# Even mixer: running sums of the pooling and of the layer norm on GpSimd instead of VectorE

## Chip, core and metric

The kernel runs on one core of a Trainium2 chip. The metric is the device time of one execution in microseconds. A core has TensorE (matmuls), VectorE, ScalarE, GpSimd and SyncE, each with its own queue of instructions, which run in program order and wait on semaphores; SBUF is the on-chip memory of 128 partitions, PSUM the banks that matmuls write.

## What is computed

The trunk of a decoder in fp32 (an even mixer, cross attention, an odd mixer, cross attention, a last norm), for a prompt of 1024 rows and eight samples of 8 rows, 1024 wide; both go through the kernel together as 1088 (padded to 1092) columns. The part that the change touches is the even mixer, cut to what matters:

```python
def multiscale_pool_minus_self(u_full, start_pos):      # windows 2, 4, 8, 16 for four channel groups
    ...
    for g, w in enumerate(POOL_WINDOWS):
        cnt = jnp.minimum(pos + 1, w).astype(jnp.float32)
        outs.append((hi[:, :, g] - lo) / cnt[None, :, None])      # sum of the last w rows / count
    return mean - uf[:, POOL_HIST:]

def even_mixer(h, hist_pool, hist_conv, start_pos, w_in, pool_w, pool_scale, conv_w, conv_b, ln_g, ln_b, w_out):
    a_in, a_gate, b_val, b_glu, b_gate = split(h @ w_in)          # 1024 channels each
    a = multiscale_pool_minus_self(concat(hist_pool, a_in), start_pos)
    a = (a grouped @ pool_w) * pool_scale * silu(a_gate)
    v = b_val * sigmoid(b_glu)
    c = causal_dwconv(concat(hist_conv, v), conv_w) + conv_b      # width 31
    c = silu(layernorm(c, ln_g, ln_b)) * silu(b_gate)             # mean and variance over 1024 channels
    return concat(a, c) @ w_out
```

The change touches nothing behind the even mixer.

## The kernel before

Everything is kept with channels on the partitions and rows along the free dimension. Each matmul with fp32 precision is three passes: a weight is split into a high half (`w_hi`) and a low half (`w_lo`, raw minus high), and so is the activation (`h_hi`, `h_lo`; `y_hi`, `y_lo`; `e_Mh`, `e_Ml`). Weights come in units of 128x512: SyncE loads a unit into one of 2 raw buffers, in the even mixer ScalarE makes the high half (`high`, L200) and GpSimd the low half (`low_all`, L207), into 4 split buffers. In this stage that is all that GpSimd does, in the order of the units. A raw buffer is free again when its low half is made.

`even_plan` writes the order of TensorE's tiles out. The 1024 channels are 8 blocks of 128; blocks come in four pairs (g), block j is `2 * g` or `2 * g + 1`. A block has four input tiles of 12 us each (two units): glu, val, ain (the pooling's input) and agate. Between the two blocks of a pair, from the second pair on, stand eight output tiles `outa` of the pair before (3 us, half a unit each); behind a pair its two `pool` tiles. After the eighth block follow the first bgate tiles, the two `sum` tiles of the layer norm (the ones-matmul over `e_S1`, `e_S2`, both 128x1092) and the last output tiles. Results alternate between two groups of PSUM banks; a tile may start when its group has been read (`freed`).

Per block, VectorE's order (function `vector`) is: `value(j)` (L968, val times sigmoid of glu, from PSUM), taps 0 to 7 of the convolution (`conv`, L984 and L988; a tap is `e_C += tap * e_V shifted`, 128x1024, with two SBUF inputs), `pooling(j)`, two taps, `pooled_low` (L1054), the convolution of the samples (L1003, L1005), further taps, among which stand the adds of eight output tiles to the residual (L1074, even blocks from 2 on) or the gating of two pool tiles (`ya`, L1063, odd blocks), the rest of the 31 taps, and `add_stats(j)`: `e_S1 += e_C` (L1019), `e_S2 += square` (L1021). The square is ScalarE's (L834), into the tile `e_P`, which the pooling, the samples' convolution and the gating share.

`pooling(j)` makes the window sum by doubling: level 1 adds neighbours of `e_A` into `e_P` (L1031), each further level adds `e_P` to itself, shifted by 2, 4, 8 (L1038); the same on the samples in rows of 23 (L1035, L1039). The window is `2 << j // 2`, so there are 1 level in blocks 0 and 1, up to 4 in blocks 6 and 7. Then it divides and subtracts: `w - 1` instructions of one column (L1043), one of the rest (L1047), one for the samples (L1049), whose end frees ScalarE's `pooled_high` (`e_Mh`). On ScalarE the agate tile is read from PSUM after that.

Of the kernel before, what the change touches and what calls it, by code (L numbers as in the profile page):

```python
# [37 lines left out]
HPOOL = 15  # L38
# [6 lines left out]
RAW, SPLIT = 2, 4  # L45
# [107 lines left out]
class Gemm:  # L153
# [45 lines left out]
            act.wait_ge(self.half, 2 * (u - SPLIT) + 2)  # L199
        c.nc.scalar.activation(c.Wh[:, u % SPLIT, :], c.Wraw[:, u % RAW, :], ACT.Copy).then_inc(self.w_hi, 1)  # L200

    def low_all(self, pool, units):

        c = self.c
        for u in range(units):
            pool.wait_ge(self.w_hi, u + 1)
            c.nc.gpsimd.tensor_tensor(c.Wl[:, u % SPLIT, :], c.Wraw[:, u % RAW, :], c.Wh[:, u % SPLIT, :].bitcast(F32),  # L207
                                      ALU.subtract).then_inc(self.w_split, 1)

    def in_tile(self, pe, u, slot, b, freed):  # L210

# [434 lines left out]
def stage_even(c, sem, G, norm, memory):  # L646
# [10 lines left out]
    UNITS = u  # L657
# [8 lines left out]
    TAPS = CONV + SIDE_OPS  # L666
# [35 lines left out]
    def wait_read(e, tile):  # L702

        e.wait_ge(freed(tile), number[tile] // 2 + 1)
# [38 lines left out]
                    sp.dma_start(CB[:, n % 2, :], scratch[n]).then_inc(c_in[n % 2], 16)  # L743

    def gpsimd(pool):
        G.low_all(pool, UNITS)
        norm.gpsimd(pool, 0, G, UNITS)

    def tensor(pe):
# [201 lines left out]
    def vector(dve):  # L951
        v = nc.vector
        sums = [0]

        def next_level(instruction, of=None):

            instruction.then_inc(level, 1)
            sums[0] += 1
            dve.wait_ge(level, sums[0])

        def value(j):

# [44 lines left out]
            dve.wait_ge(cv, done + 4)  # L1007
            v.tensor_scalar(side, side, c.prm[:, j, ROW_CONV_B:ROW_CONV_B + 1], None, ALU.add).then_inc(cv, 1)

        def add_stats(j):  # L1010
            dve.wait_ge(cv, TAPS * (j + 1))
            C = CB[:, j % 2, :]
            if j == 0:
                v.tensor_copy(S1[:, :], C).then_inc(stats, 1)
                dve.wait_ge(squared, 1)
                v.tensor_copy(PT[:, 0:1], PT[:, TA:TA + 1]).then_inc(stats, 2)
            else:
                dve.wait_ge(stats, 3 * j)
                v.tensor_tensor(S1[:, :], S1[:, :], C, ALU.add).then_inc(stats, 1)  # L1019
                dve.wait_ge(squared, j + 1)  # L1020
                v.tensor_tensor(S2[:, :], S2[:, :], PT[:, :], ALU.add).then_inc(stats, 2)  # L1021

        def pooling(j):

            w = 2 << j // 2
            wait_read(dve, ("ain", j))
            dve.wait_ge(hist_copied, 2 * j + 2)
            v.tensor_copy(AS[:, :, HPOOL:HPOOL + TS], A[:, HPOOL + T:HPOOL + TA].rearrange("p (b t) -> p b t", b=NB)
                          ).then_inc(as_new, 1)
            n = HPOOL + T  # L1030
            next_level(v.tensor_tensor(PT[:, 0:n - 1], A[:, 0:n - 1], A[:, 1:n], ALU.add))  # L1031
            dve.wait_ge(as_new, j + 1)
            dve.wait_ge(vs_new, j + 1)
            m = HPOOL + TS
            next_level(v.tensor_tensor(AT[:, :, 0:m - 1], AS[:, :, 0:m - 1], AS[:, :, 1:m], ALU.add))  # L1035
            n, m, s = n - 1, m - 1, 2
            while s < w:
                next_level(v.tensor_tensor(PT[:, 0:n - s], PT[:, 0:n - s], PT[:, s:n], ALU.add))  # L1038
                next_level(v.tensor_tensor(AT[:, :, 0:m - s], AT[:, :, 0:m - s], AT[:, :, s:m], ALU.add))  # L1039
                n, m, s = n - s, m - s, 2 * s  # L1040
# [40 lines left out]
        for g in range(4):  # L1081
            for e in range(2):
# [1009 lines left out]
```

## Time and profile before

| | us |
|---|---|
| median of 3 runs | 2694.54 (2691.12 to 6006.32) |
| the profiled execution | 2689.38 |
| its span, first to last instruction | 2687.6 |
| busy in the span: PE / PEld | 2484.9 / 2386.6 |
| DVE / ACT / POOL | 1312.9 / 504.2 / 1086.7 |

PE is TensorE's matmuls, PEld its weight loads, DVE is VectorE, ACT ScalarE and POOL GpSimd. Busy times of one engine do not overlap, those of different engines do. A line such as L988 is the line of the kernel that issued the instruction. "Idle before" is time in which the engine did nothing, with what ended it.

### The profile page before, as it was taken

To read this page: it belongs to the slowest core of one execution; us is meant where nothing else is said; L and a number is where in the kernel's file an instruction comes from. 1 tells how busy PE (TensorE), PEld (TensorE's weight loads), DVE (VectorE), ACT (ScalarE), POOL (GpSimd) and SP (SyncE) were. 2 spreads that over 40 slices of the span, in tenths; PEclk is the share of its full clock that TensorE was granted. 3 is DMA by queue.
4 is the path that set the end of the run, shared out by engine and by line. 5 is a ranking of instruction groups with operands and counts; after the bars stand their busy time and mean duration, and the time that the engine had idled before them with its cause. 6 is when DMAs were issued, how large, how long until landed. Compare 5 with 4: busy or idle time off the path is not lost.

```text
span 2687.6 us, 37527 instructions
## 1 busy us (share of the span) xinstructions
PE 2484.9 (92%) x14988; PEld 2386.6 (89%) x14988; DVE 1312.9 (49%) x1302; ACT 504.2 (19%) x922; POOL 1086.7 (40%) x735
## 2 busy tenths in 40 slices
PE   6988998897998799998999999999999997899997
PEld 5988888897998778997999999999999997798896
DVE  4899999998545332225433333343323335223223
ACT  4221222212223122114100000000000003202215
POOL 4222222222223724545644444444444446443453
PEclk8989999998999899999999999999999998899999
DMA  3111111111121213313111111111111111313332
GB/s 104 46 50 51 50 58 54 48 50 60 56 68 55 88 55 118 121 54 99 56 44 44 43 43 43 47 43 43 43 43 43 43 43 32 118 52 98 117 113 78
DMA packets 224156, 169.06 MB, mean 63 GB/s; under 512 B 10762, under 2 KB 219154, under 8 KB 224066
## 3 DMA queue, kind: packets, MB, share of 16 engines
q1 hardware_dynamic: 214080, 157.11, 19.2%
q10 hardware_dynamic: 9986, 10.68, 1.2%
q8 instruction: 66, 1.08, 0.2%
q14 instruction: 24, 0.20, 0.0%
HBM read 152.81 MB, written 14.93 MB: 62 GB/s over the span
## 4 chain that ended last, share of the span: by engine, by line
PE 64%; DVE 6%; POOL 5%; ACT 2%; issue 1%; DMA 1%; POOLq 0%; SPq 0%; ACTq 0%; DVEq 0%
PE PS L258 53%; PE PS L1301 2%; PE PS L1347 2%; PE PS L1386 2%; POOL norm_ACC L323 2%; POOL w_hi L178 1%; POOL w_lo L181 1%; DVE e_C L988 1%; PE PS L1355 1%; ACT a_E L1509 1%; PE PS L1326 1%; DVE a_st L1571 1%; PE PS L1961 0%; DVE y_lo L1603 0%; ACT y_hi L1530 0%
## 5 line engine op out<-in xcount | busy, mean ns | idle before, releaser
L178 POOL TENSOR_TENSOR w_hi<-w_raw,ones 128x512 fp32r<-128x512 f32 x288 | 395.3, 1372 | 904.7 <-PE PS L258 795.6
L258 PE MATMUL PS<-h_hi,w_hi 128*128 128x364 f32 x2880 | 646.0, 333 | 30.1 <-DVE e_P L1063 17.9
L258 PE MATMUL PS<-h_hi,w_lo 128*128 128x364 f32 x2880 | 641.3, 331 | 0.0
L258 PE MATMUL PS<-h_lo,w_hi 128*128 128x364 f32 x2880 | 640.1, 331 | 0.0
L258 PEld LDWEIGHTS PS<-h_hi,w_hi 128*128 128x128 f32 x2880 | 502.3, 190 | 35.1 <-DVE e_P L1063 19.1
L258 PEld LDWEIGHTS PS<-h_hi,w_lo 128*128 128x128 f32 x2880 | 505.2, 190 | 0.0
L258 PEld LDWEIGHTS PS<-h_lo,w_hi 128*128 128x128 f32 x2880 | 504.0, 189 | 0.0
L207 POOL TENSOR_TENSOR w_lo<-w_raw,w_hi 128x512 fp32r<-128x512 f32 x116 | 191.2, 1663 | 611.3 <-ACT w_hi L200 611.3
L181 POOL TENSOR_TENSOR w_lo<-w_raw,w_hi 128x512 fp32r<-128x512 f32 x288 | 402.2, 1397 | 22.6
L988 DVE SCALAR_TENSOR_TENSOR e_C<-e_V,prm,e_C 128x1024 f32<-128x1024 f32 x240 | 343.9, 1433 | 7.1
L258 PE MATMUL PS<-y_hi,w_hi 128*128 128x364 f32 x1152 | 263.2, 337 | 57.6 <-DVE x_res L1074 12.7
L258 PEld LDWEIGHTS PS<-y_hi,w_hi 128*128 128x128 f32 x1152 | 201.1, 193 | 67.7 <-issue 35.8
L258 PE MATMUL PS<-y_lo,w_hi 128*128 128x364 f32 x1152 | 259.2, 334 | 0.0
L258 PE MATMUL PS<-y_hi,w_lo 128*128 128x364 f32 x1152 | 258.9, 334 | 0.0
L258 PEld LDWEIGHTS PS<-y_hi,w_lo 128*128 128x128 f32 x1152 | 205.1, 192 | 0.0
L258 PEld LDWEIGHTS PS<-y_lo,w_hi 128*128 128x128 f32 x1152 | 204.4, 192 | 0.0
L1609 DVE TENSOR_TENSOR x_res<-PS,x_res 128x1092 f32<-128x1092 f32 x64 | 82.8, 1295 | 99.8 <-PE PS L258 99.8
L1563 DVE SCALAR_TENSOR_TENSOR a_Q<-PS,r_rows 128x1092 f32<-128x1092 f32 x16 | 20.7, 1294 | 209.3 <-PE PS L258 209.3
L1883 DVE TENSOR_TENSOR x_res<-PS,x_res 128x1092 f32<-128x1092 f32 x64 | 82.8, 1293 | 81.3 <-PE PS L258 80.4
L1074 DVE TENSOR_TENSOR x_res<-PS,x_res 128x1092 f32<-128x1092 f32 x64 | 82.3, 1292 | 50.2 <-PE PS L258 50.0
L1866 DVE TENSOR_TENSOR odd_CV<-PS,odd_CV 128x1092 f32<-128x1092 f32 x16 | 20.7, 1296 | 168.6 <-PE PS L258 168.6
L1838 DVE TENSOR_TENSOR odd_U<-PS,odd_XV 128x1092 f32<-128x1092 f32 x16 | 20.7, 1296 | 167.9 <-PE PS L258 167.8
(213 smaller groups left out, 2254.2 us busy)
## 6 DMA issues: line engine op xcount, KB each, us to landing
w_raw<-in_w_in_odd SPq DMA_DIRECT2D x128, 256.0 KB, 2.8
w_raw<-in_w_in_even SPq DMA_DIRECT2D x80, 256.0 KB, 3.0
a_KV<-in_cache_mem_k SPq DMA_DIRECT2D x64, 256.0 KB, 4.8
a_KV<-in_cache_mem_v SPq DMA_DIRECT2D x64, 256.0 KB, 4.5
w_raw<-in_w_out_even SPq DMA_DIRECT2D x32, 256.0 KB, 2.9
w_raw<-in_w_k SPq DMA_DIRECT2D x32, 256.0 KB, 2.8
w_raw<-in_w_v SPq DMA_DIRECT2D x32, 256.0 KB, 2.9
w_raw<-in_w_q SPq DMA_DIRECT2D x32, 256.0 KB, 2.7
```

Of the source, the lines that this page charges most:

```text
L178: c.nc.gpsimd.tensor_tensor(by_128(c.Wh[:, s, :]), by_128(c.Wraw[:, s % RAW, :]), ones, ALU.mult).then_inc(self.w_hi, 1)
L181: c.nc.gpsimd.tensor_tensor(c.Wl[:, s, :], c.Wraw[:, s % RAW, :], c.Wh[:, s, :].bitcast(F32), ALU.subtract).then_inc(self.w_split, 1)
L207: c.nc.gpsimd.tensor_tensor(c.Wl[:, u % SPLIT, :], c.Wraw[:, u % RAW, :], c.Wh[:, u % SPLIT, :].bitcast(F32), ALU.subtract).then_inc(self. ...
L258: mm = pe.matmul(ps[:, q, 0:PART], w, a[:, q * PART:(q + 1) * PART], start=first and n == 0, stop=last and n == 2)
L323: c.nc.gpsimd.tensor_tensor(c.norm_ACC[:, :], c.norm_SQ[:, 0, :] if k == 1 else c.norm_ACC[:, :], c.norm_SQ[:, k % 2, :], ALU.add).then_in ...
L988: v.scalar_tensor_tensor(CB[:, j % 2, 0:T], V[:, n:n + T], tap, CB[:, j % 2, 0:T], ALU.mult, ALU.add).then_inc(cv, 1)
L1074: v.tensor_tensor(parts(c.X[:, k, :]), bank(tile), parts(c.X[:, k, :]), ALU.add).then_inc(freed(tile), 1)
L1301: mm = pe.matmul(out[:, a, :], m[:, k, a * P:(a + 1) * P], x[:, s, cols], start=k == 0 and i == 0 and (a == 0 or not shared), stop=k == KD ...
L1347: mm = pe.matmul(c.PS[:, t % 2, 0:MEM], Q[:, d, t * P:(t + 1) * P], KT[:, d, :], start=d == 0, stop=d == 1)
L1386: pe.matmul(group(c, d)[:, q, 0:hi - lo], VN[:, a, d * P:(d + 1) * P], PT[:, a, lo:hi], start=a == 0, stop=a == 1)
L1609: v.tensor_tensor(parts(c.X[:, k, :]), group(c, k % 2)[:, :, 0:PART], parts(c.X[:, k, :]), ALU.add).then_inc(G.freed[k % 2], 1)
L1883: v.tensor_tensor(parts(c.X[:, k, :]), group(c, k % 2)[:, :, 0:PART], parts(c.X[:, k, :]), ALU.add).then_inc(G.freed[k % 2], 1)
```

## The change

GpSimd takes over the level sums of `pooling` with the copy of the sample rows (`window_sums`), and `add_stats`. Its order is now written out: all low halves up to those of agate j, then `add_stats(j - 1)`, then `window_sums(j)`; the last `add_stats` stands behind the low halves of the last `outa` tiles. VectorE waits for the levels and makes the means; the semaphore of the levels is split in two (`level` of GpSimd, `mean` of VectorE). In block 0, `e_S1` is written by a GpSimd copy.

```diff
-    def low_all(self, pool, units):
+    def low_one(self, pool, u):
         c = self.c
-        for u in range(units):
-            ...
+        pool.wait_ge(self.w_hi, u + 1)
+        c.nc.gpsimd.tensor_tensor(c.Wl[:, u % SPLIT, :], c.Wraw[:, u % RAW, :], c.Wh[:, u % SPLIT, :].bitcast(F32),
+                                  ALU.subtract).then_inc(self.w_split, 1)
...
     def gpsimd(pool):
-        G.low_all(pool, UNITS)
+        def lows_up_to(tile):
+            for u in range(made[0], last_unit[tile] + 1):
+                G.low_one(pool, u)
+            made[0] = last_unit[tile] + 1
+
+        def add_stats(j):
+            pool.wait_ge(cv, TAPS * (j + 1))
+            C = CB[:, j % 2, :]
+            if j == 0:
+                pool.wait_ge(squared, 1)
+                nc.gpsimd.tensor_copy(S1[:, :], C).then_inc(stats, 3)
+            else:
+                pool.wait_ge(stats, 3 * j)
+                tt(S1[:, :], S1[:, :], C, ALU.add).then_inc(stats, 1)
+                pool.wait_ge(squared, j + 1)
+                tt(S2[:, :], S2[:, :], PT[:, :], ALU.add).then_inc(stats, 2)
+
+        def window_sums(j):
+            ...
+            wait_read(pool, ("ain", j))
+            pool.wait_ge(hist_copied, 2 * j + 2)
+            if j:
+                pool.wait_ge(m_done, j)
+            nc.gpsimd.tensor_copy(AS[:, :, HPOOL:HPOOL + TS], A[...]).then_inc(as_new, 1)
+            pool.wait_ge(init, 4)
+            if j:
+                pool.wait_ge(stats, 3 * j)
+                pool.wait_ge(cv, TAPS * j)
+                pool.wait_ge(y_lo, j // 2 * 2)
+            n = HPOOL + T
+            next_level(tt(PT[:, 0:n - 1], A[:, 0:n - 1], A[:, 1:n], ALU.add))
+            ...
+            next_level(tt(AT[:, :, 0:m - 1], AS[:, :, 0:m - 1], AS[:, :, 1:m], ALU.add))
+            n, m, s = n - 1, m - 1, 2
+            while s < w:
+                next_level(tt(PT[:, 0:n - s], PT[:, 0:n - s], PT[:, s:n], ALU.add))
+                next_level(tt(AT[:, :, 0:m - s], AT[:, :, 0:m - s], AT[:, :, s:m], ALU.add))
+                n, m, s = n - s, m - s, 2 * s
+
+        for j in range(KD):
+            lows_up_to(("agate", j))
+            if j:
+                add_stats(j - 1)
+            window_sums(j)
+        lows_up_to(("outa", 3, KD - 1))
+        add_stats(KD - 1)
+        lows_up_to(order[-1])
         norm.gpsimd(pool, 0, G, UNITS)
...
-        def add_stats(j):
-            ...
         def pooling(j):
             w = 2 << j // 2
-            ...
+            levels = sum(2 * (i // 2 + 1) for i in range(j + 1))
+            dve.wait_ge(level, levels)
             for t in range(w - 1):
                 i = 16 - w + t
                 v.scalar_tensor_tensor(PT[:, t:t + 1], PT[:, i:i + 1], 1.0 / (t + 1), A[:, HPOOL + t:HPOOL + t + 1],
-                                       ALU.mult, ALU.subtract).then_inc(level, 1)
+                                       ALU.mult, ALU.subtract).then_inc(mean, 1)
...
                 conv(j, at, CONV)
-                add_stats(j)
```

## Rows read from the trace of the kernel before

**Rows 1.** Windows by stage: start:end, length, busy us of PE, PEld, DVE, ACT, POOL, clock.

```profile
76.70:654.10 577.40, 514.47 (x2944) 508.28 (x2942) 545.01 (x484) 134.15 (x220) 146.91 (x84) 0.94 0.17 52
654.10:889.50 235.40, 208.81 (x1216) 204.03 (x1216) 128.84 (x93) 70.81 (x84) 67.54 (x40) 0.96 0.18 59
```

**Rows 2.** Waits from 76.7 to 654.1: total us, times, longest.

```profile
DVE e_V L968 <- PE PS L258: 31.8, 4, 26.0
```

**Rows 3.** Timeline of VectorE in block 3: start us, us, instruction, idle before.

```profile
274.30 1.30 DVE L1019 TENSOR_TENSOR e_S<-e_S,e_C 128x1092 f32<-128x1092 f32 x1
278.31 2.15 DVE L1021 TENSOR_TENSOR e_S<-e_S,e_P 128x1092 f32<-128x1092 f32 x1 [2.71 <-ACT e_P L834]
282.66 1.30 DVE L968 TENSOR_TENSOR e_V<-PS,e_SG 128x1092 f32<-128x1092 f32 x1 [2.20 <-PE PS L258]
...
285.13 11.03 DVE L988 SCALAR_TENSOR_TENSOR e_C<-e_V,prm,e_C 128x1024 f32<-128x1024 f32 x7
...
301.41 0.30 DVE L1043 SCALAR_TENSOR_TENSOR e_P<-e_P,e_A 128x1 f32<-128x1 f32 x3
...
303.00 0.23 DVE L1049 SCALAR_TENSOR_TENSOR e_P<-e_SG,e_AS 128x64 f32<-128x64 f32 x1
```

**Rows 4.** Groups of VectorE by form, 76.7 to 654.1: busy us, mean ns, idle.

```profile
L1021 DVE TENSOR_TENSOR e_S<-e_S,e_P 128x1092 f32<-128x1092 f32 x7 | 12.7, 1812 | 9.9 <-ACT e_P L834 9.9
...
L1019 DVE TENSOR_TENSOR e_S<-e_S,e_C 128x1092 f32<-128x1092 f32 x7 | 10.0, 1431 | 0.2
L1031 DVE TENSOR_TENSOR e_P<-e_A 128x1038 f32<-128x1038 f32 x8 | 9.9, 1233 | 0.0
```

**Rows 5.** Timeline of VectorE from block 4's value to block 5's.

```profile
348.48 1.29 DVE L1019 TENSOR_TENSOR e_S<-e_S,e_C 128x1092 f32<-128x1092 f32 x1
...
351.31 1.29 DVE L968 TENSOR_TENSOR e_V<-PS,e_SG 128x1092 f32<-128x1092 f32 x1
...
353.77 12.87 DVE L988 SCALAR_TENSOR_TENSOR e_C<-e_V,prm,e_C 128x1024 f32<-128x1024 f32 x7
...
373.39 0.23 DVE L1049 SCALAR_TENSOR_TENSOR e_P<-e_SG,e_AS 128x64 f32<-128x64 f32 x1
...
429.65 1.29 DVE L968 TENSOR_TENSOR e_V<-PS,e_SG 128x1092 f32<-128x1092 f32 x1 [2.21 <-PE PS L258]
```

**Rows 6.** GpSimd instructions by line: ns shortest, median, longest, then starts.

```profile
L181 POOL TENSOR_TENSOR w_lo<-w_raw,w_hi x288: 1262/1289/2430, 862.1 to 2627.7; 128x512 fp32r<-128x512 f32 x144
...
L323 POOL TENSOR_TENSOR norm_ACC<-norm_ACC,norm_SQ x24: 2481/2549/3597, 871.6 to 2663.8; 128x1092 f32<-128x1092 f32 x24
```

**Rows 7.** VectorE instructions by line: ns shortest, median, longest, then starts.

```profile
L988 DVE SCALAR_TENSOR_TENSOR e_C<-e_V,prm,e_C x240: 1269/1285/2320, 80.0 to 648.3; 128x1024 f32<-128x1024 f32 x120
...
L315 DVE SCALAR_TENSOR_TENSOR h_lo<-x_res,prm,h_hi x24: 1340/2383/3698, 861.8 to 2275.8; 128x1092 fp32r<-128x1092 f32 x24
```

**Rows 8.** Timeline of GpSimd in block 3.

```profile
285.23 4.57 POOL L207 TENSOR_TENSOR w_lo<-w_raw,w_hi 128x512 fp32r<-128x512 f32 x2 [5.93 <-ACT w_hi L200]
296.39 3.52 POOL L207 TENSOR_TENSOR w_lo<-w_raw,w_hi 128x512 fp32r<-128x512 f32 x2 [6.59 <-ACT w_hi L200]
```

**Rows 9.** Timeline of ScalarE at the start of block 4.

```profile
350.15 0.27 ACT L840 ACTIVATE e_AS<-PS 128x120 f32<-128x120 f32 x1
```

**Rows 10.** The values and the last means by line: ns, first and last start.

```profile
L968 DVE TENSOR_TENSOR e_V<-PS,e_SG x8: 1289/1295/1296, 76.7 to 580.7; 128x1092 f32<-128x1092 f32 x8
...
L1049 DVE SCALAR_TENSOR_TENSOR e_P<-e_SG,e_AS x8: 226/226/228, 96.8 to 604.9; 128x64 f32<-128x64 f32 x8
```

**Rows 11.** Timeline of GpSimd in block 0.

```profile
92.21 3.28 POOL L207 TENSOR_TENSOR w_lo<-w_raw,w_hi 128x512 fp32r<-128x512 f32 x2 [6.22 <-ACT w_hi L200]
```

**Rows 12.** Timeline of GpSimd at the end of block 7.

```profile
648.44 4.49 POOL L207 TENSOR_TENSOR w_lo<-w_raw,w_hi 128x512 fp32r<-128x512 f32 x2 [7.92 <-ACT w_hi L200]
```

**Rows 13.** Timeline of TensorE behind a pause, block 2.

```profile
237.12 1.25 PE L258 MATMUL PS<-y_hi,w_hi 128*128 128x364 f32 x3 [4.32 <-POOL w_lo L207]
...
246.97 0.66 PE L258 MATMUL PS<-y_hi,w_hi 128*128 128x364 f32 x3
```

More of the change, by code:

```diff
@@ L200, in high @@
         c.nc.scalar.activation(c.Wh[:, u % SPLIT, :], c.Wraw[:, u % RAW, :], ACT.Copy).then_inc(self.w_hi, 1)
-    def low_all(self, pool, units):
+    def low_one(self, pool, u):
         c = self.c
-        for u in range(units):
-            pool.wait_ge(self.w_hi, u + 1)
-            c.nc.gpsimd.tensor_tensor(c.Wl[:, u % SPLIT, :], c.Wraw[:, u % RAW, :], c.Wh[:, u % SPLIT, :].bitcast(F32),
-                                      ALU.subtract).then_inc(self.w_split, 1)
+        pool.wait_ge(self.w_hi, u + 1)
+        c.nc.gpsimd.tensor_tensor(c.Wl[:, u % SPLIT, :], c.Wraw[:, u % RAW, :], c.Wh[:, u % SPLIT, :].bitcast(F32),
+                                  ALU.subtract).then_inc(self.w_split, 1)
     def in_tile(self, pe, u, slot, b, freed):
@@ L690, in stage_even @@
     level, m_done, m_hi, m_lo, y_hi, y_lo = sem("e_level"), sem("e_m_done"), sem("e_m_hi"), sem("e_m_lo"), sem("e_y_hi"), sem("e_y_lo")
+    mean = sem("e_mean")
     init, ln_sum, ln_sq, ln_var, ln_std, ln_r = sem("e_init"), sem("e_ln_sum"), sem("e_ln_sq"), sem("e_ln_var"), sem("e_ln_std"), sem("e_ln_r")
@@ L745, in gpsimd @@
     def gpsimd(pool):
-        G.low_all(pool, UNITS)
+        tt = nc.gpsimd.tensor_tensor
+        made = [0]
+        levels = [0]
+        def lows_up_to(tile):
[13 more added lines that the diff above has]
+                tt(S2[:, :], S2[:, :], PT[:, :], ALU.add).then_inc(stats, 2)
@@ new lines, in window_sums, with next_level @@
+        def window_sums(j):
+            def next_level(instruction):
+                instruction.then_inc(level, 1)
+                levels[0] += 1
+                pool.wait_ge(level, levels[0])
+            w = 2 << j // 2
+            wait_read(pool, ("ain", j))
+            pool.wait_ge(hist_copied, 2 * j + 2)
+            if j:
+                pool.wait_ge(m_done, j)
+            nc.gpsimd.tensor_copy(AS[:, :, HPOOL:HPOOL + TS], A[:, HPOOL + T:HPOOL + TA].rearrange("p (b t) -> p b t", b=NB)
+                                  ).then_inc(as_new, 1)
+            pool.wait_ge(init, 4)
[5 more added lines that the diff above has]
+            next_level(tt(PT[:, 0:n - 1], A[:, 0:n - 1], A[:, 1:n], ALU.add))
+            pool.wait_ge(as_new, j + 1)
+            pool.wait_ge(vs_new, j + 1)
+            m = HPOOL + TS
+            next_level(tt(AT[:, :, 0:m - 1], AS[:, :, 0:m - 1], AS[:, :, 1:m], ALU.add))
[4 more added lines that the diff above has]
+                n, m, s = n - s, m - s, 2 * s
@@ L953, in vector, with next_mean @@
         sums = [0]
-        def next_level(instruction, of=None):
-            instruction.then_inc(level, 1)
+        def next_mean(instruction):
+            instruction.then_inc(mean, 1)
             sums[0] += 1
-            dve.wait_ge(level, sums[0])
+            dve.wait_ge(mean, sums[0])
         def value(j):
@@ L1008, in conv_samples @@
             v.tensor_scalar(side, side, c.prm[:, j, ROW_CONV_B:ROW_CONV_B + 1], None, ALU.add).then_inc(cv, 1)
-        def add_stats(j):
[L1011 to L1021, printed above, removed]
         def pooling(j):
             w = 2 << j // 2
[L1026 to L1040, printed above, removed]
+            levels = sum(2 * (i // 2 + 1) for i in range(j + 1))
+            dve.wait_ge(level, levels)
             for t in range(w - 1):
@@ L1043, in pooling @@
                 v.scalar_tensor_tensor(PT[:, t:t + 1], PT[:, i:i + 1], 1.0 / (t + 1), A[:, HPOOL + t:HPOOL + t + 1],
-                                       ALU.mult, ALU.subtract).then_inc(level, 1)
+                                       ALU.mult, ALU.subtract).then_inc(mean, 1)
                 sums[0] += 1
-            dve.wait_ge(level, sums[0])
-            next_level(v.scalar_tensor_tensor(PT[:, w - 1:T], PT[:, 15:16 - w + T], 1.0 / w, A[:, HPOOL + w - 1:HPOOL + T],
+            dve.wait_ge(mean, sums[0])
+            next_mean(v.scalar_tensor_tensor(PT[:, w - 1:T], PT[:, 15:16 - w + T], 1.0 / w, A[:, HPOOL + w - 1:HPOOL + T],
                                               ALU.mult, ALU.subtract))
```

## The prediction

> **What bounds the kernel now.** I read the windows by stage first, then the waits of the even mixer, then the timelines of single blocks, because a share of busy time does not say which wait ends last. From 76.7 to 654.1 us VectorE is busy 545.0 of 577.4 us and GpSimd 146.9; TensorE is busy 514.5 [rows 1]. After that VectorE is busy in 128.8 of 235.4 us and TensorE sets the pace [rows 1]. So the mixer's first 577 us are VectorE's, with one kind of exception: it waits 31.8 us for TensorE before the gated value, in four places, 26.0 of them before block 0 [rows 2]; the other three are the odd blocks 3, 5 and 7. In block 3 the taps of block 2 end at 274.3, the two sums take 1.30 and 2.15, and VectorE still waits 2.7 for the square and 2.2 for TensorE, up to 282.66 [rows 3]. TensorE is there working through eight output tiles, a glu tile and a val tile, and these hang on the pooling's end of the even block: from that end to the next value it is 56 us (373.62 to 429.65 in blocks 4 and 5 [rows 5], 56.8 and 55.9 in the two other pairs). Every other stretch is VectorE's own: value to pooling's end, and from there to the next value where the block is odd.
>
> **What leaves VectorE.** The level sums and the copy before them (8 first levels at 1233 ns, 12 further ones at 1226 to 1725, 18 small ones on the samples at 226 to 830, 8 copies at 191), the adds to S1 at 1431 and to S2 at 1812, and two copies in block 0: 63.0 us in all, of which three groups stand in [rows 4]. No more than that can be won. But the adds of even blocks stand before a wait for TensorE, and give nothing [rows 3]. Those of odd blocks stand before a value that is ready: 348.48 to 351.31, so 2.8 us go in each of blocks 1, 3 and 5 [rows 5], and 1.8 in block 0. Outside the pooling that is 3 x 2.8 + 1.8 = 10.3 us.
>
> **What GpSimd needs for the same work.** Alone, a 128x512 subtraction took it 1289 ns and a 128x1092 add 2549, at the shortest 2481 [rows 6]. I take 2.5 for 1092 columns and, on the line between, 2.4 for 1036 and 0.6 for 160 to 176. With a gap of 0.08 after each, one level costs 3.1 us where VectorE needs 1.6. A small one in rows of 23 is in no row of GpSimd; 0.4 to 1.0 is my bound for it, which over 20 levels is -4 to +8 us. I take 0.6, the line's value.
>
> **What it does to VectorE meanwhile** is the dearer part. A convolution tap takes 1285 ns, and up to 2320 when a low half runs on GpSimd: 1.03 us lost [rows 7]. The seven taps of block 3 took 11.03 us against 9.1 undisturbed, and the two low halves beside them 4.57 instead of 2.6; in block 4 it was 12.87, with four [rows 3, 5, 8]. So the two take turns: one tap, one GpSimd instruction. Beside 1092-column adds on GpSimd a VectorE instruction with two inputs in SBUF, 1.34 us at the shortest, took up to 3.70, so 2.36 is lost [rows 7]; taps too read two tiles of SBUF. The Trainium skill, page SBUF — State Buffer, section Who interferes with whom, says that a VectorE instruction with two SBUF inputs and a GpSimd instruction that reads SBUF exclude each other for the whole instruction. The trace agrees in kind, with 1.03 of 1.29 and 2.36 of 2.5 lost; by the page's whole length the sum below would be some 6 us higher.
>
> **The new chain, value to pooling's end.** GpSimd's order in a block becomes: two low halves, S1, S2, the copy, the levels. Take t = 0 at the value's start. The first tap starts at t = 2.5 [rows 3]. All seven taps interleave with GpSimd, whose first level can't end before them: 7 x 1.30 = 9.1, two low halves 2 x 1.0, two adds 2 x 2.36, the copy 0.1, the first level 2.25 and its sample part 0.25, and 0.25 for its end: 21.2 us. The pooling's input is there by t = 13.1, so nothing waits for it. Each further level runs beside an idle VectorE, 3.1. Then VectorE makes the means: 0.1 to hear of it, then 1.65, 1.8, 2.1 and 2.8 for windows 2, 4, 8 and 16, as now (301.41 to 303.23 in block 3 [rows 3]). Two low halves wait behind the levels and run just then, 2 x 1.0; today these stand at 296.39, inside VectorE's levels [rows 8]. In sum 28.2 for window 4, 31.6 for 8 and 35.3 for 16. In block 1 the first sum is a copy, whose GpSimd price no row shows; between VectorE's 0.7 and the add's 2.4 I take 1.2, nearer to the copy: 21.4. In blocks 1, 2, 4 and 6 the value comes right behind the taps' end at 348.43, and the first tap then waits for ScalarE's history copy, at present over at 350.42 [rows 9]: 0.5 more.
>
> Now, from the eight pairs of value's start and last mean's end (first 76.7 and 97.0, last 580.7 and 605.1 [rows 10]): 20.3, 18.6, 20.8, 20.6, 22.3, 22.5, 24.5 and 24.5. After: 23.3, 21.9, 28.7, 28.2, 32.1, 31.6, 35.8 and 35.3. (Block 0, where VectorE is idle anyway: low halves from 92.21 [rows 11], then undisturbed to 94.8, copy 0.3, one level 3.1, means 1.7, end at 99.9, 3.0 late.) The differences, 3.0, 3.3, 7.9, 7.6, 9.8, 9.1, 11.3 and 10.8, make 62.8 us.
>
> **The waits that are added.** On GpSimd the window sums wait for the last block's means and taps, over before the low halves, so at no cost. Behind the sums stand the next weights' low halves. TensorE has used its agate weights by t = 19.5 and idles until the sums and one low half are done. The output tile that then starts, some 2.5 us before the pooling's end, takes 3 us, 6 at the lower clock, and VectorE's first add is 9.8 behind that end: hidden; without that cover it would cost 3 to 6 us in three blocks. On VectorE the means wait for the levels; behind them are queued 23 taps, the samples' convolution and the gating of the pool tiles, and ScalarE's gate and TensorE's tiles wait for those. So the whole difference is passed on in odd blocks, and in even ones through the 56 us chain. No DMA is moved; SP's weight loads follow the low halves as before. At the end of block 7 the two sums now follow the low halves of 648.44: these to 652.0, then 2 x 2.5, 657.0, against 654.1 now, the end of the first window [rows 1, 12]: 2.9.
>
> **Sum:** 62.8 - 10.3 + 2.9 = +55.4 us on the profiled execution's 2689.4: 2744.8. The median of the runs shown is 2694.5, 0.2% above that execution, and by the same ratio I forecast **2750 us**, 2.1% slower, right at 2%, about what a measurement of this kernel can tell from no change. With the small ones at their bounds, block 1's copy at 0.7 or 2.4, and a missed turn now and then, its own range is 2735 to 2768.
>
> **Rivals.** *Not slower: GpSimd's adds do not exclude the taps.* Its chain would then be 7.1 (low halves as measured), 5.0, 0.3 and 3.1 a level; the differences would shrink to 1 to 6 us a block, 29 in all, so +21, and if the two low halves cost the means nothing, 16 less: 2700 to 2716. It decides if less than half a us is lost per add. The 3.70 speaks against it; that it was another instruction in another stage leaves it open. 0.12.
>
> *The even blocks' loss sinks into VectorE's idle time.* Without its sums VectorE is idle for 8.4 us at the end of blocks 2, 4 and 6 (274.3 to 282.66). If TensorE's glu and val tiles there did not hang on VectorE, 7.9 + 8.4 + 8.4 = 25 us would vanish: 2725. Against it: they stand behind eight output tiles whose banks VectorE frees. 0.10.
>
> *TensorE's clock.* Behind a pause of 4.3 us three matmuls take 1.25 us, at 1.2 GHz, for some 5 us; later 0.66, at 2.4 GHz [rows 13]. The new pauses are of 10 us and more, before each pair of pool or output tiles. If each of seven costs tiles on the path 2.5 to 5 us more, that is 17 to 35: about 2776. Against it: glu and val of even blocks have 4.8 us to spare. 0.15.
>
> That the change doesn't do what it says isn't open: GpSimd's order is written out.
>
> **Chances.** Forecast 0.63, rivals 0.12, 0.10 and 0.15. Of the forecast's share 0.38 lies above 2748, the 2%. With the clock's 0.15 that is 0.53 slower; 0.45 same; 0.02 faster, for something beyond the first rival. The range runs from the upper end of the first rival to beyond the clock's: 2712 to 2785.
>
> **What would show it.** Taps of 3.6 us beside S1 and S2; 12 us from a block's first low half to its first level; VectorE idle before the first mean, by nothing in block 1 and some 9 us in blocks 6 and 7; value to last mean at 28, 32 and 35 us; the 56 us chains unchanged; 8 us of idle time before the values of blocks 3, 5 and 7. Taps that stay at 1.3 beside an add, or an undisturbed add on GpSimd far from 2.5, would make it wrong.

## The result, and the profile after

The changed kernel takes 2724.55 us (median of 4 runs, 2720.89 to 2727.37) against 2694.72 for the kernel before (4 runs; one of them took 6006.32 us, which nothing on record explains, and without it the median is 2694.54). These medians differ by 29.8 us. The ratio on record is 1.0125, 95% interval [1.0111, 1.0139], that is 1.25% or some 34 us slower; against the later and more numerous runs of the kernel before, with medians from 2690.07 to 2692.87, it is 32 to 34. The forecast was 2750, the range 2712 to 2785. The profiled execution has a span of 2722.6 us, 35.0 more than before. Below, S1 and S2 are the adds to `e_S1` and `e_S2`, and a mean is one of VectorE's divide-and-subtract instructions.

The windows by stage (columns as in [rows 1]), the first from block 0's value to GpSimd's last add to S2:

```profile
76.30:688.10 611.80, 520.74 (x2944) 513.96 (x2941) 530.49 (x420) 134.08 (x220) 255.89 (x147) 0.92 0.16 49
688.10:925.00 236.90, 210.22 (x1216) 205.46 (x1216) 128.74 (x93) 70.85 (x84) 68.75 (x41) 0.95 0.18 58
```

The stage that the change touches is 34.4 us longer, 611.8 instead of 577.4 [rows 1], and what follows is 1.0 us longer (2034.5 against 2033.5 to the end of the span). VectorE is busy 530.5 us instead of 545.0, although 63.0 us of work left it: some 46 came back as longer instructions, 30.5 in the taps (343.9 us before, 374.4 now) and 14.7 in the means (20.6 and 35.3). GpSimd is busy 255.9 instead of 146.9. The waits of the same stretch (total us, times, longest):

```profile
DVE e_V L1028 <- PE PS L257: 51.5, 4, 26.3
...
PE PS L257 <- DVE e_Ml L1088: 30.8, 4, 11.9
DVE e_P L1077 <- POOL e_SG L796: 29.6, 6, 7.6
```

VectorE's wait for TensorE before the value is up from 31.8 [rows 2] to 51.5: three times 8.4, as forecast. New is its wait for GpSimd's levels, up to 7.6 us. TensorE's wait for the low half of the means is up from this in the kernel before:

```profile
PE PS L258 <- DVE e_Ml L1054: 10.7, 4, 4.3
```

How block 3 looks now, on VectorE (start, us, instruction, idle before) and on GpSimd:

```profile
285.86 1.29 DVE L1028 TENSOR_TENSOR e_V<-PS,e_SG 128x1092 f32<-128x1092 f32 x1 [8.40 <-PE PS L257]
...
288.32 17.19 DVE L1048 SCALAR_TENSOR_TENSOR e_C<-e_V,prm,e_C 128x1024 f32<-128x1024 f32 x7
307.85 1.42 DVE L1077 SCALAR_TENSOR_TENSOR e_P<-e_P,e_A 128x1 f32<-128x1 f32 x3 [2.34 <-POOL e_SG L796]
309.31 2.19 DVE L1081 SCALAR_TENSOR_TENSOR e_P<-e_P,e_A 128x1021 f32<-128x1021 f32 x1
311.53 0.23 DVE L1083 SCALAR_TENSOR_TENSOR e_P<-e_SG,e_AS 128x64 f32<-128x64 f32 x1
```

```profile
288.42 4.56 POOL L206 TENSOR_TENSOR w_lo<-w_raw,w_hi 128x512 fp32r<-128x512 f32 x2 [5.91 <-ACT w_hi L200]
292.95 3.52 POOL L764 TENSOR_TENSOR e_S<-e_S,e_C 128x1092 f32<-128x1092 f32 x1
296.42 3.53 POOL L766 TENSOR_TENSOR e_S<-e_S,e_P 128x1092 f32<-128x1092 f32 x1
299.90 1.25 POOL L780 COPY e_AS<-e_A 128x64 f32<-128x64 f32 x1
301.10 1.91 POOL L788 TENSOR_TENSOR e_P<-e_A 128x1038 f32<-128x1038 f32 x1
303.09 1.34 POOL L792 TENSOR_TENSOR e_SG<-e_AS 128x176 f32<-128x176 f32 x1
304.51 2.78 POOL L795 TENSOR_TENSOR e_P<-e_P 128x1036 f32<-128x1036 f32 x1
307.36 0.46 POOL L796 TENSOR_TENSOR e_SG<-e_SG 128x160 f32<-128x160 f32 x1
307.90 2.52 POOL L206 TENSOR_TENSOR w_lo<-w_raw,w_hi 128x512 fp32r<-128x512 f32 x2
```

The seven first taps take 17.19 us instead of 11.03 [rows 3]. In GpSimd's order stand two low halves, S1, S2, the copy, two levels with their sample parts, and two low halves. S1 and S2 are recorded with 3.5 us each, of which 1.0 is waiting for a tap to end; the tap behind each is recorded with 3.45. From value to last mean it is 285.86 to 311.76, 25.9 us, where it was 20.6. In block 7 VectorE waits longest:

```profile
631.72 3.31 DVE L1077 SCALAR_TENSOR_TENSOR e_P<-e_P,e_A 128x1 f32<-128x1 f32 x15 [7.64 <-POOL e_SG L796]
...
636.31 0.23 DVE L1083 SCALAR_TENSOR_TENSOR e_P<-e_SG,e_AS 128x64 f32<-128x64 f32 x1
```

The shortest, median and longest of single lines, in ns, with first and last start: the taps, the add to S1, the first level, its sample part:

```profile
L1048 DVE SCALAR_TENSOR_TENSOR e_C<-e_V,prm,e_C x240: 1269/1285/3453, 79.6 to 679.6; 128x1024 f32<-128x1024 f32 x120
...
L764 POOL TENSOR_TENSOR e_S<-e_S,e_C x7: 2479/3515/3531, 209.0 to 683.2; 128x1092 f32<-128x1092 f32 x7
...
L788 POOL TENSOR_TENSOR e_P<-e_A x8: 1911/1912/1917, 91.4 to 619.7; 128x1038 f32<-128x1038 f32 x8
...
L792 POOL TENSOR_TENSOR e_SG<-e_AS x8: 479/1341/1343, 93.4 to 621.7; 128x176 f32<-128x176 f32 x8
```

A tap takes up to 3453 ns, where it was 2320 [rows 7]; an add of 1092 columns takes 2479 with VectorE idle (the last one). The first level, 1038 columns, takes 1912, in all eight blocks, and this is one of the two terms that the prediction had most wrong: 2.4 had been read from a line through other adds.

### The profile page after: what moved, and what is told of

Its sections match the earlier page's. It is cut to its first block, busy times and chain, and to the rows that moved or that the text cites. A ratio compares the mean times of both kernels' runs of the same rounds, so it can differ in the third digit from the quotient of the medians.

```text
span 2722.6 us, 37548 instructions
## 1 busy us (share of the span) xinstructions
PE 2489.5 (91%) x14988; PEld 2390.5 (88%) x14988; DVE 1296.7 (48%) x1238; ACT 504.0 (19%) x922; POOL 1195.8 (44%) x798
## 4 chain that ended last, share of the span: by engine, by line
PE 65%; POOL 6%; DVE 5%; ACT 2%; issue 2%; DMA 1%; POOLq 0%; SPq 0%; ACTq 0%; DVEq 0%
PE PS L257 55%; PE PS L1380 2%; PE PS L1334 2%; PE PS L1419 2%; POOL norm_ACC L322 2%; POOL w_hi L178 1%; POOL w_lo L181 1%; PE PS L1388 1%; PE PS L1359 1%; ACT a_E L1542 1%; DVE a_st L1604 1%; POOL e_P L795 1%; PE PS L1994 0%; DVE y_lo L1636 0%; DVE x_res L1108 0%
## 5 line engine op out<-in xcount | busy, mean ns | idle before, releaser
L257 PE MATMUL PS<-h_hi,w_hi 128*128 128x364 f32 x2880 | 643.8, 332 | 22.4 <-DVE e_P L1097 10.6
L206 POOL TENSOR_TENSOR w_lo<-w_raw,w_hi 128x512 fp32r<-128x512 f32 x116 | 184.3, 1604 | 529.3 <-ACT w_hi L200 528.7
L181 POOL TENSOR_TENSOR w_lo<-w_raw,w_hi 128x512 fp32r<-128x512 f32 x288 | 402.1, 1396 | 22.6
L1048 DVE SCALAR_TENSOR_TENSOR e_C<-e_V,prm,e_C 128x1024 f32<-128x1024 f32 x240 | 374.4, 1560 | 7.1
L257 PEld LDWEIGHTS PS<-y_hi,w_hi 128*128 128x128 f32 x1152 | 203.5, 195 | 80.3 <-issue 48.1
L1871 DVE TENSOR_TENSOR odd_U<-PS,odd_XV 128x1092 f32<-128x1092 f32 x16 | 20.7, 1296 | 168.9 <-PE PS L257 168.8
```

The costliest lines, as they stand in the source:

```text
L181: c.nc.gpsimd.tensor_tensor(c.Wl[:, s, :], c.Wraw[:, s % RAW, :], c.Wh[:, s, :].bitcast(F32), ALU.subtract).then_inc(self.w_split, 1)
L257: mm = pe.matmul(ps[:, q, 0:PART], w, a[:, q * PART:(q + 1) * PART], start=first and n == 0, stop=last and n == 2)
L1048: v.scalar_tensor_tensor(CB[:, j % 2, 0:T], V[:, n:n + T], tap, CB[:, j % 2, 0:T], ALU.mult, ALU.add).then_inc(cv, 1)
```

## The experiments

Times are medians; ratios are against runs of the kernel before on the same chip. "Value to last mean" is the interval that the prediction sums over the blocks: before 20.3, 18.6, 20.8, 20.6, 22.3, 22.4, 24.5, 24.5 (174.0 in all); in the change 21.3, 19.9, 26.1, 25.9, 29.0, 28.7, 32.4, 32.1 (215.4).

**levels_only.** The window sums stay on GpSimd, the adds go back.

```diff
         for j in range(KD):
             lows_up_to(("agate", j))
-            if j:
-                add_stats(j - 1)
             window_sums(j)
-        add_stats(KD - 1)
...
                 conv(j, at, CONV)
+                add_stats(j)
```

The `add_stats` that comes back is VectorE's of before.

> Window sums on GpSimd as in the change, the sums S1 and S2 back on VectorE. Theory (turns: a GpSimd instruction that reads SBUF keeps out a two-input VectorE instruction, and each level is slower on GpSimd): the seven first taps are back to 11 to 13 us instead of 17.2, value to last mean 21.3, 19.6, 20.5, 22.5, 23.4, 25.2, 26.9, 28.7 for blocks 0 to 7, 14 us more than before in sum; about +12 us against the kernel before, a third of the change's +30 to 35. Rival (the handover and GpSimd's own slowness carry the loss, the taps' share is small): over +25 us, with intervals near those of the change.

2707.58 us, ratio 1.0051 [1.0034, 1.0068]: 14 to 15 us slower than before. The intervals: 21.3, 18.7, 20.9, 22.5, 24.0, 25.4, 26.9, 28.8, in sum 14.4 more, and each within 1 us of the theory's. The seven first taps are at 11.0 us in blocks 3, 5 and 7, as the theory had it, but at 14.4 to 14.6 in blocks 1, 2, 4 and 6, where the levels start beside them. GpSimd in block 3:

```profile
294.80 0.40 POOL L780 COPY e_AS<-e_A 128x64 f32<-128x64 f32 x1 [6.06 <-ACT e_A L883]
295.16 1.91 POOL L788 TENSOR_TENSOR e_P<-e_A 128x1038 f32<-128x1038 f32 x1
...
299.70 0.46 POOL L796 TENSOR_TENSOR e_SG<-e_SG 128x160 f32<-128x160 f32 x1
```

The levels begin only at 294.80, when the pooling's input arrives; the taps are nearly through by then, and from there on nothing that GpSimd does in this block is hidden.

**stats_only.** The adds stay on GpSimd, the window sums go back.

```diff
         for j in range(KD):
             lows_up_to(("agate", j))
             if j:
                 add_stats(j - 1)
-            window_sums(j)
...
         def pooling(j):
...
+            dve.wait_ge(stats, 3 * j)
...
+            next_level(v.tensor_tensor(PT[:, 0:n - 1], A[:, 0:n - 1], A[:, 1:n], ALU.add))
...
```

VectorE makes the copy ahead of the added wait (which block 0 does not have) and all levels behind it, as before.

> Only S1 and S2 on GpSimd, the window sums back on VectorE. Theory (turns): two taps of each block at 3.45 us, 2.17 lost for each, so value to last mean 4.3 us longer than before in blocks 2 to 7 and less in block 1, 28 in sum, less 12 for the sums that leave VectorE, and 3 more at the end of block 7: +18 to +20 us against the kernel before. It adds up with levels_only to the change. Rival (the adds fall into idle time or run beside the taps): 10 us faster than before.

2703.55 us, ratio 1.0045 [1.0027, 1.0062]: 11 to 12 us slower. Intervals 20.3, 19.6, 25.1, 24.8, 26.9, 26.6, 29.0, 28.7: 27.0 more than before, and with levels_only's 14.4 that makes the change's 41.4. The taps (ns, shortest, median, longest):

```profile
L1016 DVE SCALAR_TENSOR_TENSOR e_C<-e_V,prm,e_C x240: 1269/1285/3464, 80.2 to 660.4; 128x1024 f32<-128x1024 f32 x120
```

The total was forecast 6 to 8 us too high. Of this 3.2 us is in the stretches from last mean to next value, which shrink by 15.2 instead of 12: an odd block's by 3.4 to 3.6 (from 48.1 to 44.5 or 44.7), block 0's by 1.5, and two even ones' by 2.2 and 0.9. Another 1.0 is in the intervals, forecast at 28. The profiled execution is 14.0 us longer in its span than the one of before; the 2 to 3 us between that and the medians are within the spread of single executions.

**blank_stats.** GpSimd as busy as in the change, but without reading SBUF for the adds.

```diff
-                tt(S1[:, :], S1[:, :], C, ALU.add).then_inc(stats, 1)
+                for _ in range(2):
+                    nc.gpsimd.memset(S1[:, :], 0.0).then_inc(blank, 1)
...
+                nc.gpsimd.memset(S1[:, 0:1], 0.0).then_inc(stats, 1)
...
```

The lines left out wait for each memset to end. The add to S2 is replaced in the same way; block 0's copy stays.

> The change, with each add to S1 and S2 replaced by two GpSimd memsets of the same tile (about as long together) and a memset of one column: the layer norm's sums are left out, so its output is not the reference's. They write SBUF but do not read it. Theory (it is GpSimd's read of SBUF that keeps out a two-input VectorE instruction): no tap beside them is longer than 1.3 us, seven taps take 11 to 13 us, and the time is about +4 us against the kernel before, 30 below the change. Rival (any GpSimd instruction blocks, or GpSimd's occupied time alone makes the loss): at most 8 us below the change.

2704.47 us, ratio 1.0046 [1.0029, 1.0063], 20 us below the change. VectorE and GpSimd in block 3:

```profile
281.83 11.03 DVE L1057 SCALAR_TENSOR_TENSOR e_C<-e_V,prm,e_C 128x1024 f32<-128x1024 f32 x7
```

```profile
286.44 2.08 POOL L765 MEMSET e_S<- 128x1092 f32 x2
...
288.61 2.08 POOL L772 MEMSET e_S<- 128x1092 f32 x2
```

Seven taps in 11.03 us, with two low halves beside them and four memsets of 1.0 us that cost them nothing. So it is not that GpSimd is busy, it is that it reads SBUF. The expectation on the time failed: some 12 us slower than the kernel before instead of 4, and 20 below the change instead of 30. The intervals sum to 193.9, 5.5 more than levels_only's: the memsets take 4.4 us in GpSimd's order, so the levels follow late in blocks 2, 4 and 6 (4.3), and block 1 still has its copy (1.2). Another 2.2 stands at the end of block 7.

**half_stats.** The adds over half the columns.

```diff
-                tt(S1[:, :], S1[:, :], C, ALU.add).then_inc(stats, 1)
+                tt(S1[:, 0:TP // 2], S1[:, 0:TP // 2], CB[:, j % 2, 0:TP // 2], ALU.add).then_inc(stats, 1)
...
-                tt(S2[:, :], S2[:, :], PT[:, :], ALU.add).then_inc(stats, 2)
+                tt(S2[:, 0:TP // 2], S2[:, 0:TP // 2], PT[:, 0:TP // 2], ALU.add).then_inc(stats, 2)
```

> The change, with S1 and S2 added over the first 546 of 1092 columns only, so the layer norm's sums of the other columns are left out. Theory (a tap loses about the add's whole length, 1.1 instead of 2.17 us): value to last mean 2.1 us shorter than in the change in blocks 2 to 7, about 14 us less than the change in all. Rival (the price is a fixed turn per instruction): within 3 us of the change.

2705.46 us, ratio 1.0042 [1.0025, 1.0059], 19 us below the change. In block 3, the two taps beside the adds and the first add:

```profile
291.44 4.58 DVE L1048 SCALAR_TENSOR_TENSOR e_C<-e_V,prm,e_C 128x1024 f32<-128x1024 f32 x2
```

```profile
290.28 2.35 POOL L764 TENSOR_TENSOR e_S<-e_S,e_C 128x546 f32<-128x546 f32 x1
```

A tap beside an add took 2.27 us instead of 3.45, so it loses 0.98 to 546 columns and 2.17 to 1092: the loss grows with the length, and is no fixed price per instruction. The intervals of blocks 2 to 7 are 1.9 to 2.4 us shorter, 12.6 in all, and the end of block 7 is 2.5 shorter. The two profiled executions differ by 17.1 us; what is left of that and of the medians' 19 lies in stretches that vary from execution to execution.

**sum_behind.** S1 behind the next block's window sums.

```diff
             if j:
-                add_stats(j - 1)
+                add_squares(j - 1)
             window_sums(j)
+            if j:
+                add_sums(j - 1)
```

`add_squares` is the add to S2, `add_sums` that to S1.

> The change, with the add to S1 (and block 0's copy) moved behind the window sums of the next block; S2 has to stay ahead of them, since they overwrite the tile of the square. Theory (turns): one tap less at 3.45, 3.5 us less before the levels, but the add now stands where the means begin and blocks one of them for 2.2: value to last mean 1 to 1.5 us shorter than in the change in blocks 2 to 7, in all 6 to 10 us less than the change. Rival (what hurts is only the wait for the levels): 3.5 us a block, 20 and more less than the change.

2725.26 us, ratio 1.0117 [1.0097, 1.0136]: as the change. Neither theory had the number; the intervals (25.7, 26.4, 28.7, 29.4, 32.1, 32.7 for blocks 2 to 7) are 0.3 or 0.4 shorter in even blocks and 0.5 or 0.6 longer in odd ones. GpSimd and VectorE behind the levels of block 3:

```profile
305.31 2.54 POOL L768 TENSOR_TENSOR e_S<-e_S,e_C 128x1092 f32<-128x1092 f32 x1
307.81 3.49 POOL L206 TENSOR_TENSOR w_lo<-w_raw,w_hi 128x512 fp32r<-128x512 f32 x2
```

```profile
305.27 2.68 DVE L1083 SCALAR_TENSOR_TENSOR e_P<-e_P,e_A 128x1 f32<-128x1 f32 x3 [2.90 <-POOL e_SG L799]
...
310.21 1.17 DVE L1089 SCALAR_TENSOR_TENSOR e_P<-e_SG,e_AS 128x64 f32<-128x64 f32 x1
```

S1 and two low halves now fall on the means, and three of VectorE's instructions there lose 2.4, 1.0 and 0.9 us. And in odd blocks GpSimd's copy can't start before the pooling's input, 13.2 us behind the value where it was 14.0, so most of the 3.5 us ahead of it only became waiting. The moved add lost its tap and met a mean instead.

**shifts.** Why the first level takes 1.91 us.

```diff
-            next_level(tt(PT[:, 0:n - 1], A[:, 0:n - 1], A[:, 1:n], ALU.add))
+            shift = (1, 2, 3, 4, 6, 8, 16, 32)[j]
+            next_level(tt(PT[:, 0:n - 1], A[:, 0:n - 1], A[:, shift:shift + n - 1], ALU.add))
```

> The change, with the second input of the first level shifted by 1, 2, 3, 4, 6, 8, 16 and 32 columns in blocks 0 to 7 instead of by 1, so the window sums of blocks 1 to 7 are others. In the change a GpSimd add of 1038 to 1032 columns took 1.91 us where its inputs are 1, 2 or 4 columns apart, and 2.34 at 8 apart (1024 columns). Theory (the distance of the two inputs makes it): 1.91 up to 4, 2.37 from 8 on, 6 open. Rival (the width, or that the tile is its own output): 1.91 in all blocks.

One run, 2729.2 us. The first level of blocks 3, 4 and 5, with its two inputs 4, 6 and 8 columns apart:

```profile
298.37 1.91 POOL L789 TENSOR_TENSOR e_P<-e_A 128x1038 f32<-128x1038 f32 x1
...
370.04 2.02 POOL L789 TENSOR_TENSOR e_P<-e_A 128x1038 f32<-128x1038 f32 x1
...
457.14 2.42 POOL L789 TENSOR_TENSOR e_P<-e_A 128x1038 f32<-128x1038 f32 x1
```

The other five: 1.91 or 1.92 at shifts 1, 2 and 3, 2.42 and 2.41 at 16 and 32. Same tiles, same width: the distance makes it, up to 4 columns 1.91, 6 columns 2.02, and 2.42 at 8, 16 and 32. The intervals of blocks 5 to 7 are 0.5 longer than in the change, as the 0.5 of one level should give.

**copy_on_scalar.** Does each GpSimd instruction cost a tap?

```diff
-            nc.gpsimd.tensor_copy(AS[...], A[...]).then_inc(as_new, 1)
...
         def pool_tail(j):
-            act.wait_ge(as_new, j + 1)
+            wait_read(act, ("ain", j))
+            if j:
+                act.wait_ge(m_done, j)
+            s.activation(AS[...], A[...], ACT.Copy).then_inc(as_new, 1)
+            act.wait_ge(as_new, j + 1)
```

> The change, with the copy of the sample rows made by ScalarE, so that GpSimd's first level follows directly on its add to S2. In the change a tap went between S2 and the copy, and none between the copy (0.1 us of its own) and the first level; the prediction had counted one for each. Theory (one tap per GpSimd instruction, but the copy and the level pass on one turn): the tap now goes between S2 and the level, value to last mean as in the change within 0.3 us. Rival (the prediction's count: each of GpSimd's instructions costs a turn): 1.3 us a block, about 8 us less than the change.

2720.69 us, ratio 1.0104 [1.0088, 1.0119], and intervals 0.2 us shorter in each block: the theory. The rival's 1.3 us a block is not there; it is the intervals that decide, since the total, 3.9 us below the change, lies between the two. S2 and the first level in block 3:

```profile
295.18 3.52 POOL L766 TENSOR_TENSOR e_S<-e_S,e_P 128x1092 f32<-128x1092 f32 x1
299.04 2.52 POOL L786 TENSOR_TENSOR e_P<-e_A 128x1038 f32<-128x1038 f32 x1 [0.34 <-ACT e_AS L910]
```

Without the copy the level itself waits for the tap, 2.52 against 1.91. In the change the copy had waited for it (1.25 at 299.90), and the level got in right behind the copy, ahead of the tap that VectorE had ready at the same moment. One tap, not two, went between S2 and the level.

**held_lows, gate_lows.** Two edits to the kernel before that touch only the low halves: GpSimd held until VectorE's levels are made; and the low halves of agate made by VectorE.

```diff
+            pool.wait_ge(level, levels + 2 * n)
```

```diff
-                conv(j, 0, 8)
+                conv(j, 0, 2)
+                agate_lows(j)
+                conv(j, 2, 8)
```

The wait of held_lows stands behind the low halves of agate j in GpSimd's order. `agate_lows` makes the two subtractions of L207 on VectorE, and GpSimd waits for their `w_split`.

> The kernel before, with GpSimd held after the low halves of each agate tile until VectorE's levels of the block are made; nothing else moves. small_parts holds them in the same way, and its seven first taps in even blocks took 11.2 us instead of 12.9. Theory (a held low half only meets another two-input instruction of VectorE, later): value to last mean as before within 0.5 us, and no difference within 2 us. Rival (the hold is the larger part of what small_parts gained): 4 to 6 us faster than before.

> The kernel before, with the two low halves of each agate tile, which in every block stand beside taps, made by VectorE itself behind its second tap; GpSimd waits for them. Theory: a low half beside a tap costs VectorE 0.92, made by itself 0.68: 16 x 0.24 = 4 us faster than before. Rival (VectorE now waits for ScalarE's high halves, and GpSimd's later ones move): no difference or slower.

held_lows: 2689.24 us, ratio 0.9993 [0.9983, 1.0003], no difference, and the intervals are up by 0 to 0.4, though the seven taps of even blocks fell from 12.9 to 11.0: what a tap no longer loses, a mean or the next tap does. gate_lows: 2688.18 us, ratio 0.9991 [0.9981, 1.0], 2 to 3 us faster by the medians and at the edge of no difference; the intervals shrink by 3.2 in sum of the 4 expected.

**small_parts, small_copy_scalar, small_and_gate.** The kernel before, with only the levels on the samples (64 to 176 columns) on GpSimd, and with them the copy (small_parts), or the copy on ScalarE (small_copy_scalar), or small_parts and gate_lows together.

```diff
+            nc.gpsimd.tensor_copy(AS[...], A[...]).then_inc(as_new, 1)
+            next_level(tt(AT[:, :, 0:m - 1], AS[:, :, 0:m - 1], AS[:, :, 1:m], ALU.add))
+            while s < w:
+                next_level(tt(AT[:, :, 0:m - s], AT[:, :, 0:m - s], AT[:, :, s:m], ALU.add))
...
+            dve.wait_ge(small, sum(i // 2 + 1 for i in range(j + 1)))
```

The first four lines stand on GpSimd behind the low halves of agate j, the last on VectorE ahead of the samples' mean; VectorE keeps its wide levels.

> The kernel before, with only the copy of the sample rows and the levels on the samples (64 to 176 columns) on GpSimd; the wide levels and S1, S2 stay on VectorE. Theory: 20 x 0.36 + 8 x 0.1 = 8 us leave VectorE, whose wide levels run meanwhile; each small GpSimd instruction keeps it out for 0.1 to 0.3, some 4 to 5 us; 3 to 4 us faster than before. Rival (each turn costs more than the small instruction saves): slower than before by up to 3 us.

> small_parts with the copy of the sample rows made by ScalarE, so that GpSimd has only the levels on the samples. Theory (the gain is what leaves VectorE, 8 us, less some 4 that GpSimd's small instructions cost it; the copy is 0.1 us on either engine): value to last mean as in small_parts within 0.3 us a block, 3 to 5 us faster than before; small_parts' median of 9 us then holds some chance. Rival (small_parts gained more than its parts, by the order of GpSimd): 8 to 10 us faster again.

> The kernel before with both edits that gained: the copy and the levels on the samples on GpSimd, and the agate tiles' low halves made by VectorE. Theory (both take away what VectorE does or waits for, in different places, and add up): small_parts was 9 us and gate_lows 2.5 us faster than before at the median, so 10 to 13 us faster. Rival (GpSimd's small instructions already profit from the order, the second edit adds only VectorE's own 0.68 per half): no better than small_parts alone, 7 to 10 us.

small_parts: 2681.85 us, ratio 0.996 [0.9946, 0.9973], 0.4% faster than before and 1.6% than the change, the lowest median of all kernels run. small_copy_scalar: 2686.31, ratio 0.9985 [0.9976, 0.9994]; small_and_gate: 2685.56, 0.9977 [0.9968, 0.9986]. Block 3 of small_parts on VectorE and GpSimd:

```profile
281.09 1.30 DVE L1004 TENSOR_TENSOR e_V<-PS,e_SG 128x1092 f32<-128x1092 f32 x1 [2.19 <-PE PS L257]
...
294.51 1.27 DVE L1065 TENSOR_TENSOR e_P<-e_A 128x1038 f32<-128x1038 f32 x1
295.82 1.40 DVE L1068 TENSOR_TENSOR e_P<-e_P 128x1036 f32<-128x1036 f32 x1
...
300.01 1.20 DVE L1079 SCALAR_TENSOR_TENSOR e_P<-e_SG,e_AS 128x64 f32<-128x64 f32 x1
```

```profile
294.29 0.40 POOL L768 COPY e_AS<-e_A 128x64 f32<-128x64 f32 x1 [6.06 <-ACT e_A L862]
294.77 1.35 POOL L773 TENSOR_TENSOR e_SG<-e_AS 128x176 f32<-128x176 f32 x1
296.20 1.33 POOL L776 TENSOR_TENSOR e_SG<-e_SG 128x160 f32<-128x160 f32 x1
297.61 3.53 POOL L206 TENSOR_TENSOR w_lo<-w_raw,w_hi 128x512 fp32r<-128x512 f32 x2
```

The wide levels follow each other in 1.3 and 1.4 us, the sample parts run beside them. The intervals sum to 168.4 (169.2 with the copy on ScalarE, 164.6 with gate_lows) against 174.0. So the gain that the profiles show is 5.6 us, and 4 us of it stayed in small_copy_scalar's time. That small_parts gained 9 at the median is not explained by its trace, whose own execution, 2687.56, is the slowest of its five; and the two edits together gave less than small_parts alone. In the intervals they do add up (9.5 us, from 5.6 and 3.2), in the medians they do not. What is shown is a gain of 4 us or so for the sample parts on GpSimd; the other 5 stay open.

## Why the prediction was right in kind and too high

The time came out on the side that was forecast, but by 30 to 34 us instead of 55. It lies below the sum's own range of 2735 to 2768 and inside the wide one only. It also lies on the 2725 of the second rival, whose mechanism the trace rules out: that agreement is chance. And it is under the 2% that the forecast took as the line between slower and the same, where it had 0.53 on slower and 0.45 on the same.

**What bounds the kernel** held: the whole loss lies in the mixer's first stage, and the even blocks' adds gave nothing but idle time (2.2 to 8.4 us before the values of blocks 3, 5 and 7).

**Turns between the engines** held, and carry the result. A tap loses 2.17 us to a 1092-column add, 0.98 to half of it, nothing to a memset (half_stats, blank_stats). The Trainium skill's rule of the page SBUF — State Buffer, section Who interferes with whom, also says that an instruction of GpSimd that only writes does not keep a two-input one out, and blank_stats shows that. Its whole instruction length (2.48) would be 0.3 too much per tap.

**The chain from value to last mean** is the term that was mis-sized: 62.8 us forecast, 41.4 measured. In block 3 it was 28.2 against 25.9, by these steps of the working. First, "all seven taps interleave with GpSimd, whose first level can't end before them" was wrong: only six had ended when that level and its sample part did, since the copy and the level passed on one tap (copy_on_scalar); 1.3 less. Second, the level of 1038 columns took 1.91, not the 2.4 of the line through two adds of separate tiles, because its inputs lie 1 column apart (shifts); 0.5 less. The later levels at shifts 2 and 4 need 0.5 less too, which over the 17 levels of blocks 1 to 7 is an estimate of 8 us, from 2.4 less 1.91; the missing tap, in six blocks, is as much. Third, two adds cost the taps 2.17, not the 2.36 taken from the longest of another instruction; 0.4. The rest is the two low halves (0.91 each, taken at 1.0) and the end of the instruction, 0.2 each. Against them the second level with its sample part took 0.3 more (3.4 us instead of 3.1), as it met the seventh tap. In blocks 6 and 7 the third and fourth level gave another 0.9, which makes their 32.4 and 32.1 against 35.8 and 35.3. In block 1 the taps outlast the only level, and VectorE never waits. In block 0 the working put two low halves ahead of the copy that are of the next block's weights and stand behind the level: 1.0 us more instead of 3.0. The means beside two low halves took 3.94 us, forecast 3.9. The sample parts took 0.33 to 0.48, around the lower bound of 0.4, where 0.6 was taken. (They are 20, not the 18 of the prediction's list; its 63.0 us holds them all.)

**What left the path** was forecast at 10.3 and is 12.2: 1.6 in block 0, 3.4 to 3.6 instead of 2.8 in blocks 1, 3 and 5, since between the last mean and the last tap one low half less meets a tap (45.2 to 44.5).

**The 56 us chain** was to stay: 58.1, 57.2 and 56.0 now, 2.6 more in all. That the change makes it longer is not shown. The three chains sum to 171.3 now and to 168.7 before; but copy_on_scalar and sum_behind, where GpSimd has nearly the same work, have 168.9 each, and gate_lows, where it has none of it, 171.2. In block 2 a low half met VectorE's instruction ahead of the first add (1.35 instead of 0.25 us), TensorE's pause before the third output tile grew from 4.3 [rows 13] to 5.4 us, and the tile behind it ran at 1.25 us for three matmuls, at 1.2 GHz, as before:

```profile
240.14 1.25 PE L257 MATMUL PS<-y_hi,w_hi 128*128 128x364 f32 x3 [5.43 <-DVE x_res L1108]
```

It came 1.1 us later behind the last mean than before, and the next value with it. But held_lows, gate_lows and small_copy_scalar, without the change's adds, have the same pause of 5.3 to 5.4 us there. So nothing of the third rival's price is shown, although the granted clock of the stage is 0.92 where it was 0.94. Of its pauses of 10 us and more one came, before pool tiles (11.9, the longest of the four waits for the means' low half), and the stretches of odd blocks do not show it; before output tiles the longest was 7.8.

**The end of block 7** was forecast at +2.9 and is +2.7.

The sum of these, 41.4 - 12.2 + 2.6 + 2.7 = 34.5, is what the stage grew by; the span's 35.0 has 0.5 more outside it. The first rival (no exclusion) and the second (loss sunk into idle time) fell: taps of 3.45 us, and idle time that is still there.

## What to carry to other kernels

Work moved from VectorE to GpSimd did not leave VectorE here, because its next instructions have two inputs in SBUF and GpSimd's read SBUF too: price it by what GpSimd's instruction takes from VectorE's next one (here 2.17 us for an add that VectorE made in 1.3), not by the busy time that goes. What gained here was narrow instructions that run beside wide ones, some 4 us; memsets, which do not read SBUF, cost the taps nothing. Whether the move pays where VectorE waits anyway was not tried. And before the loss is summed over a chain, take the duration from an instruction with the same operands, not just the same width, and count turns only where the other engine still has something to run.

## What the runs showed of the hardware

- GpSimd's add of 1038 columns took 1.91 us with its inputs up to 4 columns (16 bytes) apart, 2.02 at 6 and 2.42 at 8, 16 and 32; in place at shifts 2 and 4 also 1.91, at 8 (1024 columns) 2.34. Why is open.
- A GpSimd memset of 1092 columns took 1.01 us and cost the taps beside it nothing; a read of one input does keep them out: beside block 0's copy, 2.09 us in its record, a tap took 1.99, so it lost 0.71.
- GpSimd's copy of 64 columns (0.24 us at the shortest) handed its turn to GpSimd's next instruction, not to the VectorE tap that got ready at the same moment, in each of blocks 1 to 7 of the change; behind its adds of 1092 columns VectorE had its turn each time. What decides there was not tried.
